# Last norm without turning back: squares summed during the second MLP, the factor in PSUM, the result stored with features on the partitions

## The chip, the cores and the metric

The kernel runs on one core of a Trainium2 chip. The metric is the device time of one execution in microseconds (us), from the start to the end of the program on that core. Of several executions the median counts. Below, TensorE is PE, VectorE is DVE, ScalarE is ACT, GpSimd is POOL and SyncE is SP.

## The reference

A trunk of two layers (an even mixer and an odd mixer, each followed by an MLP) over 1024 prompt tokens and 64 sample tokens, 1024 features, all in float32. What matters here is the last MLP and what follows it:

```python
def rmsnorm(x, w):
    xf = x.astype(jnp.float32)
    y = xf * lax.rsqrt(jnp.mean(xf * xf, axis=-1, keepdims=True) + EPS)
    return (y * w.astype(jnp.float32)).astype(x.dtype)

def sq_relu_mlp(h, w_up, w_down):
    a = jax.nn.relu(h @ w_up)
    return (a * a) @ w_down
...
        xp = xp + sq_relu_mlp(rmsnorm(xp, norm_mlp[layer]), w_up[layer], w_down[layer])
        xs = xs + sq_relu_mlp(rmsnorm(xs, norm_mlp[layer]), w_up[layer], w_down[layer])
...
    y_prompt = rmsnorm(xp, norm_final)
    y_sample = rmsnorm(xs, norm_final)
```

## The kernel before

The residual `xT` lives in SBUF for the whole program with the features on the partitions: `[128, 8, 1088]`, eight feature blocks `k` of 128, and 1088 tokens (1024 prompt, 64 sample) along the free dimension. The program is a row of stages: `load`, the even mixer's stages, `mlp0`, the odd mixer's stages, `mlp1`, `store`. Inside a stage each engine has its own list of instructions, in the order in which the code writes them, and the engines wait for one another only through semaphores. Between two stages all engines meet at a barrier, so nothing of a stage starts before every engine has ended the stage before.

An MLP stage has an up part and a down part. The down part has 16 units `v` (4 blocks of the hidden dimension times 4 groups of two feature blocks), each of 7 products (steps), with numbers up to `STEPS`. For each step ACT rounds a weight tile to its high part (`w_high`), POOL takes the low part (`w_low`), PE multiplies, and DVE adds the product onto `xT` (`down_add`). The last 28 steps are the last block; its group `g` finishes feature blocks `2g` and `2g + 1` of `xT`.

`mlp_stage` takes an argument `following`: the weights that the next stage wants first. In `mlp0` it is set. Then ACT and DVE also do, within the last 28 steps, what `SquaresAhead` holds: ACT squares the finished feature blocks 0 to 6 one by one (`square`, line 285), and DVE adds them up into `acc` (`add`, line 291), so that the next norm needs only the square of block 7. Block 6 is squared after the very last `down_add` and then added, before the stage ends. In `mlp1` `following` is `None`, and none of this is done. POOL has two inputs in SBUF in each of its subtractions, and so has DVE in the `add`.

`store_stage` turns the residual back and norms it, tile by tile, nine tiles of 128 tokens (the last of 64), through four PSUM tiles `tp` and four slots of `y`:

* PE transposes the eight feature blocks of a tile into `tp` (line 189); from tile 4 on it waits until DVE has emptied the slot.
* ACT squares the tile and sums along the features (line 200), then takes the root (line 202, `Sqrt`, one table load ahead of the first).
* DVE takes the reciprocal (line 211), and multiplies the tile in PSUM by it and by the weight row (line 215), into `y`. From tile 4 on it waits until the slot's DMA has landed.
* SP first brings the weight row, repeated over all partitions, then stores each tile (line 224), 4 KB per token, contiguous in memory. At the end it waits for all stores.

Of the kernel before, what the change touches and what calls it, by code (L numbers as in the profile page):

```python
# [32 lines left out]

CHUNKS = [(0, 384), (384, 352), (736, 352)]
NC = len(CHUNKS)
# [4 lines left out]
LAT = KV_LORA + ROPE  # L40
# [123 lines left out]

def store_stage(nc, K):


    with Stage(nc, "store") as s:
        y, sq = s.sb("y", [P, 4, D]), s.sb("sq", [P, D])
        mean, root, rstd = s.sb("mean", [P, 9]), s.sb("root", [P, 9]), s.sb("rstd", [P, 9])  # L170
        weight = s.sb("weight", [P, D])
        tp = [s.ps(f"tp{i}", [P, D]) for i in range(4)]
        weight_in = s.sem("weight_in")
        turned, squared, rooted, inverted, normed = (s.sem(n) for n in ("turned", "squared", "rooted", "inverted", "normed"))
        y_out = [s.sem(f"y_out{i}") for i in range(4)]
        block = s.block()
        yp, ys = K.y_prompt, K.y_sample
        TILES = 9

        def rows(tile):  # L180
            return P if tile < 8 else NS

        @block.tensor
        def _(pe):
            for tile in range(TILES):
                if tile >= 4:
                    pe.wait_ge(normed, tile - 3)
                for k in range(KD):
                    last = pe.transpose(tp[tile % 4][0:rows(tile), k * P:(k + 1) * P],  # L189
                                        K.xT[:, k, tile * P:tile * P + rows(tile)], K.ident[:])  # L190
                last.then_inc(turned, 1)

        @block.scalar
        def _(act):
            for tile in range(TILES):
                n = rows(tile)
                act.wait_ge(turned, tile + 1)
                if tile:
                    act.wait_ge(squared, tile)
                act.activation(sq[0:n], tp[tile % 4][0:n], ACT.Square, accum_out=mean[0:n, tile:tile + 1]).then_inc(squared, 1)  # L200
                act.wait_ge(squared, tile + 1)
                act.activation(root[0:n, tile:tile + 1], mean[0:n, tile:tile + 1], ACT.Sqrt, scale=1.0 / D,  # L202
                               bias=K.eps[0:n, 0:1]).then_inc(rooted, 1)

        @block.vector
        def _(dve):
            dve.wait_ge(weight_in, 16)
            for tile in range(TILES):
                n = rows(tile)
                dve.wait_ge(rooted, tile + 1)  # L210
                dve.reciprocal(rstd[0:n, tile:tile + 1], root[0:n, tile:tile + 1]).then_inc(inverted, 1)  # L211
                dve.wait_ge(inverted, tile + 1)
                if tile >= 4:
                    dve.wait_ge(y_out[tile % 4], 16 * (tile // 4))  # L214
                dve.scalar_tensor_tensor(out=y[0:n, tile % 4, :], in0=tp[tile % 4][0:n], scalar=rstd[0:n, tile:tile + 1],  # L215
                                         in1=weight[0:n, :], op0=ALU.mult, op1=ALU.mult).then_inc(normed, 1)

        @block.sync
        def _(sp):
            sp.dma_start(weight[:], K.norm_final.rearrange("(a d) -> a d", a=1).broadcast_to([P, D])).then_inc(weight_in, 16)  # L220
            for tile in range(TILES):
                sp.wait_ge(normed, tile + 1)
                dst = yp[tile * P:(tile + 1) * P, :] if tile < 8 else ys
                sp.dma_start(dst, y[0:rows(tile), tile % 4, :]).then_inc(y_out[tile % 4], 16)
            for i in range(4):
                sp.wait_ge(y_out[i], 16 * ((TILES + 3 - i) // 4))


class Norm:
# [155 lines left out]
def mlp_stage(nc, K, name, norm, w_up, w_down, following):  # L385
# [35 lines left out]
    with Stage(nc, name) as s:  # L421
# [25 lines left out]
        block = s.block()  # L447
# [179 lines left out]
        def _(act):  # L627
# [117 lines left out]
            for i in range(FIRST - SLOTS_UP + 1, STEPS + 1):  # L745
                if i in copies:
                    copy(*copies[i])
                for m, j in squares.get(i, []):
                    square(m, j)
                if i == FIRST - 1:  # L750
                    x_high(4)
                for j in highs.get(i, []):
                    w_high(j)
                for b, n in forms_at.get(i, []):
                    a_high(b, n)
                if following is not None and i > STEPS - GROUPS * N and (i - STEPS_UP) % N == 0:
# [83 lines left out]
        def _(dve):  # L840
# [144 lines left out]
            for i in range(FIRST + 1, STEPS + 1):  # L985
# [17 lines left out]
                for b, n, k in lows.get(i, []):  # L1003
                    a_low(b, n, k)
                squares_in = {9: 1, 16: 2, 19: 3, 23: 4, 26: 5}
                if following is not None and i - (STEPS - GROUPS * N) in squares_in:
                    ahead.add(dve, squares_in[i - (STEPS - GROUPS * N)])
            if following is not None:
                ahead.add(dve, KD - 2)

        @block.tensor
        def _(pe):
# [3088 lines left out]
def program(nc, K):  # L4101
    with ExitStack() as stack:
        def keep(name, shape, dt=F32):
            return stack.enter_context(nc.sbuf_tensor(name, shape, dt))

        K.xT = keep("xT", [P, KD, T])
        K.ident, K.ones = keep("ident", [P, P]), keep("ones", [P, P])
        K.norms, K.eps = keep("norms", [P, 4, KD]), keep("eps", [P, 1])
        K.first, K.acc = keep("first", [P, KD * P]), keep("acc", [P, T])
        def columns(w):  # L4110
            return w[:, 0:P].rearrange("(k p) n -> p k n", p=P)
# [46 lines left out]
    return rows.reshape(T, KD, P).transpose(2, 1, 0)  # L4158


def norm_columns(norm_mix, norm_mlp):
    return np.stack([norm_mix[0], norm_mlp[0], norm_mix[1], norm_mlp[1]]).reshape(4, KD, P).transpose(2, 0, 1)


OUTPUTS = dict(y_prompt=(1, SEQ, D), y_sample=(NB, TS, D), mla_rows_prompt=(1, 1, SEQ, LAT),
               mla_rows_sample=(1, NB, TS, LAT), hgrn_state_prompt=(1, 1, HEADS, P, P),
               hgrn_state_sample=(1, NB, HEADS, P, P), gla_state_prompt=(1, 1, HEADS, P, 2 * P),
               gla_state_sample=(1, NB, HEADS, P, 2 * P))
# [2 lines left out]
def bind(nc, a, o):  # L4171

    K = Kit()
# [17 lines left out]
    K.y_prompt, K.y_sample = o["y_prompt"][0], o["y_sample"].rearrange("b t d -> (b t) d")  # L4191
# [21 lines left out]
```

## Time and profile before

| what | value |
|---|---|
| median of 3 runs | 3063.89 us |
| lowest and highest of the 3 runs | 3062.39 us, 3070.06 us |
| the profiled execution, its own time | 3069.54 us |
| the profiled execution, its span | 3067.8 us |
| PE busy | 2965.6 us (97%) |
| PEld busy (weight loads) | 2749.4 us (90%) |
| DVE, ACT, POOL busy | 1624.0, 1264.4, 1635.5 us |

The span reaches from the first to the last instruction in the trace. The execution's own time is 1.74 us longer than the span, and that rest lies around it. Times in rows of the trace are us from the span's start. Busy time says how long an engine had an instruction under way. It says nothing of who waits for it.

### The profile page before, as it was taken

The page shows a single profiled execution, that of the slowest core. Times are in us where ns is not written, and L with a number is a line of the kernel's source. Part 1 is how long each engine was busy: PE and PEld are TensorE (multiplying, and loading weights), DVE is VectorE, ACT ScalarE, POOL GpSimd, SP SyncE. Part 2 cuts the span into 40 slices and gives each one's busy share as a digit, 9 for nine tenths or more (in the row PEclk, how much of TensorE's full clock was granted, in tenths as well). Part 3 has the DMA queues.
Part 4 walks back from the last instruction along what each step waited for, and adds up shares of the span by engine and source line. Part 5 has one row for each costly group of instructions (what it writes and reads, how often), then busy time and mean ns, then how long its engine had stood idle before and what let it go on. Part 6 is the DMA issues. An engine that isn't in the chain of part 4 may idle for free. (4 is left out here: it accounts for less than half of the span.)

```text
span 3067.8 us, 55744 instructions
## 1 busy us (share of the span) xinstructions
PE 2965.6 (97%) x22693; PEld 2749.4 (90%) x22693; DVE 1624.0 (53%) x2245; ACT 1264.4 (41%) x2182; POOL 1635.5 (53%) x1372
## 2 busy tenths in 40 slices
PE   8999999999999999998999989999999999989998
PEld 7998667777777999998999979998899999989998
DVE  3222365566554375447666626643545654476665
ACT  3211435665554344344444343322444333344443
POOL 1112103455441158778999714741111687789994
PEclk9999999999999999999999999999999999999999
DMA  5122205666663234445443134667631444454432
GB/s 182 42 85 79 71 15 183 206 226 233 214 247 112 56 108 152 131 150 202 154 144 136 50 125 139 231 226 261 223 121 50 140 147 133 154 199 142 148 137 80
DMA packets 297917, 447.44 MB, mean 146 GB/s; under 512 B 18528, under 2 KB 195616, under 8 KB 297536
## 3 DMA queue, kind: packets, MB, share of 16 engines
q1 hardware_dynamic: 276928, 352.95, 34.2%
q0 software_dynamic: 19872, 88.62, 8.3%
q8 instruction: 182, 2.98, 0.4%
q10 hardware_dynamic: 864, 2.31, 0.2%
q14 instruction: 71, 0.58, 0.1%
HBM read 318.47 MB, written 125.35 MB: 145 GB/s over the span
## 5 line engine op out<-in xcount | busy, mean ns | idle before, releaser
L112 PE MATMUL mlp_X<-mlp_f_hi,mlp_w_hi 128*128 128x272 f32 x1968 | 569.1, 289 | 13.5 <-DVE xT L924 11.6
L113 PE MATMUL mlp_X<-mlp_f_lo,mlp_w_hi 128*128 128x272 f32 x1968 | 569.3, 289 | 0.0
L114 PE MATMUL mlp_X<-mlp_f_hi,mlp_w_lo 128*128 128x272 f32 x1968 | 568.5, 289 | 0.0
L768 POOL TENSOR_TENSOR mlp_w_lo<-mlp_raw,mlp_w_hi 128x256 fp32r<-128x256 f32 (+1 forms) x348 | 345.4, 999 | 161.8 <-ACT mlp_w_hi L652 120.5
L112 PEld LDWEIGHTS mlp_X<-mlp_f_hi,mlp_w_hi 128*128 128x128 f32 x1968 | 371.8, 189 | 16.0 <-DVE xT L924 13.9
L113 PEld LDWEIGHTS mlp_X<-mlp_f_lo,mlp_w_hi 128*128 128x128 f32 x1968 | 372.3, 189 | 0.0
L114 PEld LDWEIGHTS mlp_X<-mlp_f_hi,mlp_w_lo 128*128 128x128 f32 x1968 | 372.1, 189 | 0.0
L768 POOL TENSOR_TENSOR mlp_w_lo<-mlp_sums,mlp_w_hi 128x256 fp32r<-128x256 f32 (+1 forms) x276 | 299.4, 1085 | 14.7 <-ACT mlp_w_hi L652 11.4
L112 PE MATMUL mlp_Z<-mlp_f_hi,mlp_w_hi 128*128 128x272 f32 x976 | 281.5, 288 | 3.9 <-ACT mlp_ev L691 2.3
L113 PE MATMUL mlp_Z<-mlp_f_lo,mlp_w_hi 128*128 128x272 f32 x976 | 281.4, 288 | 0.0
L114 PE MATMUL mlp_Z<-mlp_f_hi,mlp_w_lo 128*128 128x272 f32 x976 | 281.0, 288 | 0.0
L924 DVE TENSOR_TENSOR xT<-xT,mlp_X 128x544 f32<-128x544 f32 x256 | 184.1, 719 | 141.3 <-PE mlp_X L114 139.6
L652 ACT ACTIVATE mlp_w_hi<-mlp_raw 128x256 fp32r<-128x256 f32 (+1 forms) x340 | 158.7, 468 | 205.8 <-PE mlp_X L114 125.8
L652 ACT ACTIVATE mlp_w_hi<-mlp_sums 128x256 fp32r<-128x256 f32 (+1 forms) x276 | 130.1, 480 | 231.3 <-POOL mlp_sums L768 134.5
L112 PEld LDWEIGHTS mlp_Z<-mlp_f_hi,mlp_w_hi 128*128 128x128 f32 x976 | 183.5, 188 | 5.5 <-ACT mlp_ev L691 2.7
L112 PE MATMUL odd_bank<-odd_x_hi,odd_w_hi 128*128 128x352 f32 (+1 forms) x552 | 181.7, 329 | 5.5 <-POOL odd_w_lo L2983 5.5
L113 PEld LDWEIGHTS mlp_Z<-mlp_f_lo,mlp_w_hi 128*128 128x128 f32 x976 | 183.8, 188 | 0.0
L114 PEld LDWEIGHTS mlp_Z<-mlp_f_hi,mlp_w_lo 128*128 128x128 f32 x976 | 183.6, 188 | 0.0
L114 PE MATMUL odd_bank<-odd_x_hi,odd_w_lo 128*128 128x352 f32 (+1 forms) x552 | 180.8, 328 | 0.0
L113 PE MATMUL odd_bank<-odd_x_lo,odd_w_hi 128*128 128x352 f32 (+1 forms) x552 | 180.8, 328 | 0.0
L112 PE MATMUL even_bank<-even_x_hi,even_w_hi 128*128 128x352 f32 (+1 forms) x504 | 166.2, 330 | 0.0
L114 PE MATMUL even_bank<-even_x_hi,even_w_lo 128*128 128x352 f32 (+1 forms) x504 | 164.7, 327 | 0.0
(573 smaller groups left out, 7551.1 us busy)
## 6 DMA issues: line engine op xcount, KB each, us to landing
hidden<-mlp_ev SPq DMA_DIRECT2D x224, 272.0 KB, 2.3
mlp_f_lo_plain<-hidden SPq DMA_DIRECT2D x112, 544.0 KB, 5.2
mlp_raw<-in_w_down SPq DMA_DIRECT2D x64, 512.0 KB
mlp_raw<-in_w_up SPq DMA_DIRECT2D x48, 512.0 KB
projections<-odd_zout SPq DMA_DIRECT2D x24, 544.0 KB, 4.2
forms<-gla_f SPq DMA_DIRECT2D x20, 544.0 KB
projections<-even_zout SPq DMA_DIRECT2D x16, 544.0 KB
first<-in_w_up SPq DMA_DIRECT2D x16, 512.0 KB, 4.5
```

Of the source, the lines that this page charges most:

```text
L112: pe.matmul(out, w_hi, x_hi, start=first, stop=False, skip_group_check=onto)
L113: pe.matmul(out, w_hi, x_lo, start=False, stop=False, skip_group_check=onto)
L114: return pe.matmul(out, w_lo, x_hi, start=False, stop=last, skip_group_check=onto)
L652: act.activation(slot(i)[0], src, ACT.Copy).then_inc(whi_done, 1)
L768: pool.tensor_tensor(to, x, y, op).then_inc(done_by, 1)
L924: dve.tensor_tensor(dst, dst, read_x(bank), ALU.add).then_inc(added, 1)
```

## The change

The last norm is done in the layout in which the residual lies. Three parts:

* In `mlp1` too, ACT squares feature blocks 0 to 6 within the last 28 steps and DVE adds them into `acc`, by the code that `mlp0` already runs. The tests for `following` around these lines are gone.
* `store_stage` works on three chunks of tokens (`CHUNKS`: 384, 352, 352). ACT squares block 7. PE sums over the partitions by a product with a matrix of ones, once on `acc` and once on the square of block 7, onto the same PSUM bank. ACT forms the factor as exp(-0.5 ln(mean + eps)) and writes it into a PSUM bank. DVE multiplies each of the 8 feature blocks of a chunk by the factor and by the weight column, and SP stores two blocks at a time.
* The weight of the last norm comes in with the other norms' columns (`K.norms` is 5 x 8 wide instead of 4 x 8, which moves what lies behind it in SBUF by 32 bytes). The result is stored as `[128, 8, 1088]`, and is brought into the reference's shape outside the device.

```diff
 def store_stage(nc, K):
+    FINAL = 4
...
+        y, sq, logs = s.sb("y", [P, KD, T]), s.sb("sq", [P, T]), s.sb("logs", [P, T])
+        mean, rstd = [s.ps(f"mean{c}", [P, 512]) for c in range(NC)], [s.ps(f"rstd{c}", [P, 512]) for c in range(NC)]
...
+        @block.scalar
+        def _(act):
+            for t0, tn in CHUNKS:
+                act.activation(sq[:, t0:t0 + tn], K.xT[:, KD - 1, t0:t0 + tn], ACT.Square).then_inc(squared, 1)
+            for c, (t0, tn) in enumerate(CHUNKS):
+                act.wait_ge(mean_in, c + 1)
+                act.activation(logs[:, t0:t0 + tn], mean[c][:, 0:tn], ACT.Ln, scale=1.0 / D, bias=K.eps[:, 0:1]).then_inc(logged, 1)
+                act.wait_ge(logged, c + 1)
+                act.activation(rstd[c][:, 0:tn], logs[:, t0:t0 + tn], ACT.Exp, scale=-0.5).then_inc(rstd_ready, 1)
...
         @block.tensor
         def _(pe):
-            for tile in range(TILES):
-                if tile >= 4:
-                    pe.wait_ge(normed, tile - 3)
-                for k in range(KD):
-                    last = pe.transpose(tp[tile % 4][0:rows(tile), k * P:(k + 1) * P],
-                                        K.xT[:, k, tile * P:tile * P + rows(tile)], K.ident[:])
-                last.then_inc(turned, 1)
...
+            for c, (t0, tn) in enumerate(CHUNKS):
+                pe.matmul(mean[c][:, 0:tn], K.ones[:], K.acc[:, t0:t0 + tn], start=True, stop=False)
+            for c, (t0, tn) in enumerate(CHUNKS):
+                pe.wait_ge(squared, c + 1)
+                pe.matmul(mean[c][:, 0:tn], K.ones[:], sq[:, t0:t0 + tn], start=False, stop=True).then_inc(mean_in, 1)
...
         @block.vector
         def _(dve):
...
+            for c, (t0, tn) in enumerate(CHUNKS):
+                dve.wait_ge(rstd_ready, c + 1)
+                for k in range(KD):
+                    dve.scalar_tensor_tensor(out=y[:, k, t0:t0 + tn], in0=K.xT[:, k, t0:t0 + tn], scalar=K.norms[:, FINAL, k:k + 1],
+                                             in1=rstd[c][:, 0:tn], op0=ALU.mult, op1=ALU.mult).then_inc(normed, 1)
 
         @block.sync
         def _(sp):
...
+            for c, (t0, tn) in enumerate(CHUNKS):
+                for k in range(0, KD, 2):
+                    sp.wait_ge(normed, KD * c + k + 2)
+                    sp.dma_start(K.y_turned[:, k:k + 2, t0:t0 + tn], y[:, k:k + 2, t0:t0 + tn]).then_inc(y_out, 16)
+            sp.wait_ge(y_out, 16 * NC * KD // 2)
...
-                if following is not None and i > STEPS - GROUPS * N and (i - STEPS_UP) % N == 0:
+                if i > STEPS - GROUPS * N and (i - STEPS_UP) % N == 0:
...
-                if following is not None and i - (STEPS - GROUPS * N) in squares_in:
+                if i - (STEPS - GROUPS * N) in squares_in:
                     ahead.add(dve, squares_in[i - (STEPS - GROUPS * N)])
-            if following is not None:
-                ahead.add(dve, KD - 2)
+            ahead.add(dve, KD - 2)
...
-        K.norms, K.eps = keep("norms", [P, 4, KD]), keep("eps", [P, 1])
+        K.norms, K.eps = keep("norms", [P, 5, KD]), keep("eps", [P, 1])
```

Line numbers after the change are lower by 17 from the MLP on, so line 268 of the changed kernel is line 285 of the one before, line 274 is 291, and line 907 is 924.

ACT, from the last weight tiles of `mlp1` to the end of the program. Before:

```order
L652 ACTIVATE mlp_w_hi<-mlp_raw 128x256
L74 UNCONDITIONAL_BRANCH
L193 UNCONDITIONAL_BRANCH
L200 ACTIVATE store_sq,store_mean<-store_tp 128x1024
L202 ACT_TABLE_LOAD
L202 ACTIVATE store_root<-store_mean,eps 128x1
L200 ACTIVATE store_sq,store_mean<-store_tp 128x1024
L202 ACTIVATE store_root<-store_mean,eps 128x1
```

The same place after the change:

```order
L635 ACTIVATE mlp_w_hi<-mlp_raw 128x256
L268 ACTIVATE mlp_ev<-xT 128x1088 x3
L74 UNCONDITIONAL_BRANCH
L177 UNCONDITIONAL_BRANCH
L180 ACTIVATE store_sq<-xT 128x384
L180 ACTIVATE store_sq<-xT 128x352 x2
L183 ACT_TABLE_LOAD
L183 ACTIVATE store_logs<-store_mean,eps 128x384
L185 ACT_TABLE_LOAD
L185 ACTIVATE store_rstd<-store_logs 128x384
L183 ACT_TABLE_LOAD
L183 ACTIVATE store_logs<-store_mean,eps 128x352
```

Three squares (of blocks 4, 5 and 6) now stand between the last weight tile and the end of the stage, and in the last stage each logarithm and each exponential has a table load ahead of it, six in all, where there was one.

DVE, the end of `mlp1` and the last stage. Before, one reciprocal and one wide product per tile, nine times:

```order
L924 TENSOR_TENSOR xT<-xT,mlp_X 128x544
L74 UNCONDITIONAL_BRANCH
L205 UNCONDITIONAL_BRANCH
L211 RECIPROCAL store_rstd<-store_root 128x1
L215 SCALAR_TENSOR_TENSOR store_y<-store_tp,store_rstd,store_weight 128x1024
```

After the change:

```order
L274 TENSOR_TENSOR acc<-acc,mlp_ev 128x1088
L907 TENSOR_TENSOR xT<-xT,mlp_Z 128x544
L907 TENSOR_TENSOR xT<-xT,mlp_X 128x544
L274 TENSOR_TENSOR acc<-acc,mlp_ev 128x1088
L74 UNCONDITIONAL_BRANCH
L195 UNCONDITIONAL_BRANCH
L200 SCALAR_TENSOR_TENSOR store_y<-xT,norms,store_rstd 128x384 x8
L200 SCALAR_TENSOR_TENSOR store_y<-xT,norms,store_rstd 128x352 x16
```

One sum of squares now stands behind the last addition onto `xT`, and the last stage has 24 narrower products instead of nine wide ones and nine reciprocals.

## Rows read from the trace of the kernel before

**Rows 1.** The page: span, and busy time with share and instructions.

```profile
span 3067.8 us, 55744 instructions
PE 2965.6 (97%) x22693; PEld 2749.4 (90%) x22693; DVE 1624.0 (53%) x2245; ACT 1264.4 (41%) x2182; POOL 1635.5 (53%) x1372
```

**Rows 2.** Chain that ended last, last 22 us: start, duration, what.

```profile
3046.14 1.08 PE store_tp L189 x8
...
3054.35 5.14 DMA out_y_prompt<-store_y
```

**Rows 3.** Timeline of DVE, last stage and the step before it.

```profile
3044.09 0.72 DVE L924 TENSOR_TENSOR xT<-xT,mlp_X 128x544 f32<-128x544 f32 x1 [0.79 <-PE mlp_X L114]
...
3050.26 1.28 DVE L215 SCALAR_TENSOR_TENSOR store_y<-store_tp,store_rstd,store_weight 128x1024 f32<-128x1024 f32 x1
...
3062.36 1.27 DVE L215 SCALAR_TENSOR_TENSOR store_y<-store_tp,store_rstd,store_weight 64x1024 f32<-64x1024 f32 x1
```

**Rows 4.** Timeline of DVE, last steps of `mlp0`, then one row in `mlp1`.

```profile
1730.78 0.72 DVE L924 TENSOR_TENSOR xT<-xT,mlp_X 128x544 f32<-128x544 f32 x1 [0.79 <-PE mlp_X L114]
...
1732.93 1.70 DVE L291 TENSOR_TENSOR acc<-acc,mlp_ev 128x1088 f32<-128x1088 f32 x1
...
1761.62 0.72 DVE L924 TENSOR_TENSOR xT<-xT,mlp_X 128x544 f32<-128x544 f32 x1 [0.46 <-PE mlp_X L114]
1763.51 1.29 DVE L291 TENSOR_TENSOR acc<-acc,mlp_ev 128x1088 f32<-128x1088 f32 x1 [1.18 <-ACT mlp_ev L285]
...
3013.88 0.72 DVE L924 TENSOR_TENSOR xT<-xT,mlp_X 128x544 f32<-128x544 f32 x1 [0.79 <-PE mlp_X L114]
```

**Rows 5.** Timeline of POOL, `mlp0`, while DVE adds the first square.

```profile
1733.45 1.79 POOL L768 TENSOR_TENSOR mlp_w_lo<-mlp_sums,mlp_w_hi 128x256 fp32r<-128x256 f32 x1
```

**Rows 6.** Timeline of ACT and of PE behind `mlp0`'s end.

```profile
1765.99 0.63 ACT L319 ACTIVATE odd_w_hi<-first 128x512 fp32r<-128x512 f32 x1 [2.51 <-PEq L76]
...
1766.16 3.75 PE L121 MATMUL odd_sum<-ident 128*128 128x128 f32 x16 [3.69 <-PEq L76]
```

**Rows 7.** Windows: busy by engine, granted clock (PEclk), DMA share, GB/s.

```profile
1766.10:1769.50 3.40, 3.34 (x16) 3.37 (x17) 2.45 (x3) 3.40 (x5) 0.54 (x2) 0.50 0.56 127
```

**Rows 8.** Timeline of PE and ACT, first norm of the program.

```profile
37.98 3.52 PE L260 MATMUL even_sum<-acc,ones 128*128 128x512 f32 x4 [1.92 <-DVE acc L291]
...
39.83 0.69 ACT L268 ACTIVATE even_rstd<-even_sum,eps 128x512 f32<-128x512 f32 x1 [1.30 <-PE even_sum L260]
41.53 0.69 ACT L268 ACTIVATE even_rstd<-even_sum,eps 128x512 f32<-128x512 f32 x1 [1.02 <-PE even_sum L260]
...
43.68 1.28 ACT L271 ACT_TABLE_LOAD   x1
44.97 1.11 ACT L271 ACTIVATE even_rstd<-even_rstd 128x1088 f32<-128x1088 f32 x1
```

**Rows 9.** Timeline of PE, the norm behind `mlp0`.

```profile
1784.22 1.88 PE L260 MATMUL odd_sum<-acc,ones 128*128 128x512 f32 x4
```

**Rows 10.** Groups by shape, ACT then DVE: busy us, mean ns of one.

```profile
L2855 ACT ACTIVATE gla_f<-odd_sum,odd_bias 128x384 f32<-128x384 f32 x4 | 2.3, 580 | 14.5 <-PE odd_sum L3050 14.4
...
L3571 DVE SCALAR_TENSOR_TENSOR gla_s<-gla_s,gla_last_dec,gla_R 128x256 f32<-128x256 f32 x32 | 14.0, 477 | 6.6 <-PE gla_R L3401 4.8
...
L300 DVE SCALAR_TENSOR_TENSOR even_x_lo<-xT,norms,even_x_hi 128x1088 fp32r<-128x1088 f32 x8 | 10.4, 1348 | 4.6 <-ACT even_x_hi L297 4.6
```

**Rows 11.** Timeline of DVE: runs of like instructions without a pause.

```profile
25.73 2.61 DVE L300 SCALAR_TENSOR_TENSOR even_x_lo<-xT,norms,even_x_hi 128x1088 fp32r<-128x1088 f32 x2
...
46.12 2.75 DVE L1287 TENSOR_TENSOR even_zout<-even_bank,even_rstd 128x384 f32<-128x384 f32 x6 [8.20 <-ACT even_rstd L271]
```

**Rows 12.** Window as in rows 7: store of latent rows, 1280 bytes each.

```profile
367.00:368.00 1.00, 0.98 (x4) 0.50 (x4) 0.89 (x3) 0.00 (x0) 0.80 (x2) 0.50 1.05 392
```

**Rows 13.** DMA view, 14 to 26 us: GB/s in 40 slices, the load under way.

```profile
GB/s 337 261 365 396 258 240 260 199 250 259 283 285 290 290 294 290 287 268 85 9 0 0 0 0 0 0 0 0 0 0 0 0 0 0 0 0 0 0 0 0
...
first<-in_w_in_even SPq DMA_DIRECT2D x1, 512.0 KB
```

More of the change, by code:

```diff
@@ L165, in store_stage @@
 def store_stage(nc, K):
+    FINAL = 4
     with Stage(nc, "store") as s:
[L169 to L175, printed above, removed]
@@ L176, in store_stage @@
-        block = s.block()
[L177 to L181, printed above, removed]
+        y, sq, logs = s.sb("y", [P, KD, T]), s.sb("sq", [P, T]), s.sb("logs", [P, T])
+        mean, rstd = [s.ps(f"mean{c}", [P, 512]) for c in range(NC)], [s.ps(f"rstd{c}", [P, 512]) for c in range(NC)]
+        squared, mean_in, logged, rstd_ready, normed = (s.sem(n) for n in (
+            "squared", "mean_in", "logged", "rstd_ready", "normed"))
@@ new lines, in store_stage @@
+        y_out = s.sem("y_out")
+        block = s.block()
+        @block.scalar
[7 more added lines that the diff above has]
+                act.activation(rstd[c][:, 0:tn], logs[:, t0:t0 + tn], ACT.Exp, scale=-0.5).then_inc(rstd_ready, 1)
@@ L183, in _ @@
         @block.tensor
         def _(pe):
-            for tile in range(TILES):
-                if tile >= 4:
-                    pe.wait_ge(normed, tile - 3)
-                for k in range(KD):
-                    last = pe.transpose(tp[tile % 4][0:rows(tile), k * P:(k + 1) * P],
-                                        K.xT[:, k, tile * P:tile * P + rows(tile)], K.ident[:])
-                last.then_inc(turned, 1)
[L193 to L203, printed above, removed]
+            for c, (t0, tn) in enumerate(CHUNKS):
+                pe.matmul(mean[c][:, 0:tn], K.ones[:], K.acc[:, t0:t0 + tn], start=True, stop=False)
@@ L205, in _ @@
+            for c, (t0, tn) in enumerate(CHUNKS):
+                pe.wait_ge(squared, c + 1)
+                pe.matmul(mean[c][:, 0:tn], K.ones[:], sq[:, t0:t0 + tn], start=False, stop=True).then_inc(mean_in, 1)
         @block.vector
         def _(dve):
[L207 to L216, printed above, removed]
+            for c, (t0, tn) in enumerate(CHUNKS):
[3 more added lines that the diff above has]
+                                             in1=rstd[c][:, 0:tn], op0=ALU.mult, op1=ALU.mult).then_inc(normed, 1)
@@ L218, in _ @@
         @block.sync
         def _(sp):
[L220 to L226, printed above, removed]
+            for c, (t0, tn) in enumerate(CHUNKS):
+                for k in range(0, KD, 2):
+                    sp.wait_ge(normed, KD * c + k + 2)
+                    sp.dma_start(K.y_turned[:, k:k + 2, t0:t0 + tn], y[:, k:k + 2, t0:t0 + tn]).then_inc(y_out, 16)
@@ L4158, in turned_tokens, with norm_columns @@
     return rows.reshape(T, KD, P).transpose(2, 1, 0)
-def norm_columns(norm_mix, norm_mlp):
-    return np.stack([norm_mix[0], norm_mlp[0], norm_mix[1], norm_mlp[1]]).reshape(4, KD, P).transpose(2, 0, 1)
-OUTPUTS = dict(y_prompt=(1, SEQ, D), y_sample=(NB, TS, D), mla_rows_prompt=(1, 1, SEQ, LAT),
+def norm_columns(norm_mix, norm_mlp, norm_final):
+    return np.stack([norm_mix[0], norm_mlp[0], norm_mix[1], norm_mlp[1], norm_final]).reshape(5, KD, P).transpose(2, 0, 1)
+OUTPUTS = dict(y_turned=(P, KD, T), mla_rows_prompt=(1, 1, SEQ, LAT),
                mla_rows_sample=(1, NB, TS, LAT), hgrn_state_prompt=(1, 1, HEADS, P, P),
@@ L4190, in bind @@
     K.x_save = nc.dram_tensor("residual", [P, KD, T], F32, kind="Internal").ap()
-    K.y_prompt, K.y_sample = o["y_prompt"][0], o["y_sample"].rearrange("b t d -> (b t) d")
+    K.y_turned = o["y_turned"]
     K.rows_prompt = o["mla_rows_prompt"][0, 0]
@@ L4205 @@
         **inputs, **constants(), "x_turned": turned_tokens(inputs["x_prompt"], inputs["x_sample"]),
-        "c_norms": norm_columns(inputs["norm_mix"], inputs["norm_mlp"])}.items()}
+        "c_norms": norm_columns(inputs["norm_mix"], inputs["norm_mlp"], inputs["norm_final"])}.items()}
     a = {n[3:]: nc.dram_tensor(n, x.shape, mybir.dt.from_np(x.dtype), kind="ExternalInput").ap()
@@ L4211 @@
     result = run_bass_kernel_spmd(nc, [arrays], core_ids=[0]).results[0]
-    return tuple(result[f"out_{n}"] for n in OUTPUTS)
+    rest = {n: result[f"out_{n}"] for n in OUTPUTS}
+    y = rest.pop("y_turned").transpose(2, 1, 0).reshape(T, D)
+    return (np.ascontiguousarray(y[0:SEQ]).reshape(1, SEQ, D), np.ascontiguousarray(y[SEQ:T]).reshape(NB, TS, D), *rest.values())
```

## The prediction

> **What bounds the kernel now.** I read the page first. PE is busy for 2965.6 of 3067.8 us [rows 1], so nothing that the change touches on other engines matters where PE has work. The one place with little PE work is the end. So the next view was the chain of what ended last, over the last 22 us. PE's transposes stand in it only once, at 3046.14. Behind them come ACT's square and root, and then DVE's products and one store of 5.14 us [rows 2]. The reader is to see that the last stage is a chain through four engines, with DVE and the stores as its long part.
>
> The timeline of DVE gives the marks that I count from. The last addition onto `xT` ends at 3044.09 + 0.72 = 3044.81. Call this moment E. The first product starts at 3050.26 (E + 5.45), the last one ends at 3062.36 + 1.27 = 3063.63 (E + 18.82) [rows 3]. The span ends 4.17 us later [rows 1]. So the whole tail behind E is 23.0 us, 0.75% of the span. This is all that the new last stage could ever save. A change of more than 0.3% (9.2 us), which is about what a measurement of this kernel can tell from no change, needs 40% of it.
>
> **The squares in the second MLP.** The trace holds the same code in `mlp0`. From the addition at 1730.78, just ahead of the first square, to the last one at 1761.62 it took 30.84 us. The same 20 steps of `mlp1` without the squares took 3044.09 - 3013.88 = 30.21 us [rows 3, 4]. So E moves by **+0.63 us**. The loss has a place: DVE's first sum of squares takes 1.70 us, and POOL's subtraction that starts beside it takes 1.79 us [rows 4, 5], though it is no wider than the others. The low part of a weight is then late for PE. The other squares and sums, 6 of ACT and 5 of DVE, lie beside PE's products and cost nothing more: ACT is busy 41% and DVE 53% of the span [rows 1]. Without that cover each sum would cost its 1.3 to 1.7 us.
>
> Block 6 has no cover. Its square waits for the last addition, its sum for the square, and the barrier for both. In `mlp0` the last addition ends at 1761.62 + 0.72 = 1762.34, the sum starts at 1763.51 and takes 1.29 [rows 4], ACT starts the next stage at 1765.99 and PE at 1766.16 [rows 6]. So ACT starts at E + 3.65 and PE at E + **3.82**. Before, PE started at 3046.14 [rows 2], which is E + 1.33.
>
> **The sum over the features.** The PE rests 3.69 us behind `mlp0`, and when it comes back the granted clock is 0.50, the 1.2 GHz level [rows 6, 7]. The rest behind `mlp1` will be as long, by the same code. Before, PE was back at E + 1.33. So I take the product with ones at the low clock. In the first norm of the program ACT's logarithms start 41.53 - 39.83 = 1.70 us apart for 512 columns, which is 3.32 ns per column, and the first starts 1.85 us behind PE's start, so 0.15 us is lag [rows 8]. The first chunk is complete after all 1088 columns of `acc` and 384 of the square: 1472 x 3.32 ns + 0.15 = **5.03 us**. ACT's three squares of block 7 take at most 0.58 each and are hidden by this, as is the first table load.
>
> **The factor.** A logarithm from PSUM on 384 columns takes 0.58 [rows 10], and I take the exponential at the same price. Between them the program order shows a table load: 1.28, from 43.68 to 44.96, and the exponential starts at 44.97 [rows 8]. Sum **2.44 us**. Each further chunk needs two loads and two functions on ACT, 2 x 1.28 + 2 x 0.58 = 3.72 us, less than DVE needs for a chunk (4.3, below). So only the first chunk's factor is on the path. The Trainium skill, page "ScalarE: Activation LUTs", section "Table sets: the hidden batching unit", says that logarithm and exponential share a set, so that one load serves both. By that rule the factor would take 1.16 us and the sum at the end would be 1.3 us lower. The program order shows six loads, so I don't use it.
>
> **The products.** The nearest row has the very kinds of operands (SBUF, a scalar by pointer, PSUM): 477 ns for 256 columns. The same instruction on 1088 columns of SBUF takes 1348 ns [rows 10]. Between them lie 1.047 ns per column, so 384 columns take 611 ns and 352 take 578. All 24, one after another with no overlap, would be 14.1 us: the upper bound. Back to back they overlap: two of 1088 columns take 2.61 instead of 2.70 us [rows 11], 0.09 each, so 14.1 - 23 x 0.09 = **12.1 us**, and this I take. The lower bound are six plain additions from PSUM on the same widths, in 2.75 us [rows 11]: four such runs are 11.0 us.
>
> **The stores.** 4.46 MB in 12.1 us ask for 368 GB/s. Rows are now 1536 or 1408 bytes instead of 4096. A store of 1280-byte rows ran at 392 GB/s [rows 12], so the stores keep up. No slot is used twice, so DVE never waits for one; before, the store of 5.14 us stood in the chain for that reason [rows 2]. Behind the last product the old 4.17 us remain, and the last store is 360 KB instead of 262 KB, 0.25 us at 392 GB/s: **4.42 us**. The 512 KB weight load goes away, hidden before and worth nothing.
>
> **Sum.** The last product ends at E + 3.82 + 5.03 + 2.44 + 12.1 = E + 23.4, where it was E + 18.82: +4.6. With +0.63 for E and +0.25 for the store that is **+5.5 us**. The profiled execution (3069.54) would become 3075.0. It lies 5.65 us above the median of the runs shown, and nothing in the tail explains this, so I set the difference on the median: 3063.9 + 5.5 = **3069.4 us**. What is saved (transposes, slots, nine reciprocals) is paid for by 2.5 us more ahead of the barrier, a cold PE and more instructions on DVE.
>
> **Rivals.**
> * *PE comes back at full clock.* Then 1024 columns take at most 1.88 us [rows 9], the 1472 columns 2.70, and the sum is 2.2 us lower: +3.3, **3067.2**. Against it speaks that the same rest ended at 0.50 in `mlp0` [rows 7].
> * *The stores are the bound.* The lowest steady rate that I find for a load by rows of 512 bytes is about 290 GB/s [rows 13]. At that rate 4.46 MB take 15.4 us instead of 12.1: +8.8, **3072.7**. The row at 392 GB/s speaks against it.
> * *ACT's switching becomes the bound, and the kernel is slower.* Place: the two loads per chunk. If a switch cost 1.28 + x, the last factor would be ready at E + 11.3 + x + 2 (3.72 + 2x), the last chunk's products (3.9) follow, and the whole is +4.8 + 5x. At twice the row, x = 1.28, it is +11.2, **3075.1**. It passes 0.3% when a switch costs 2.2 us. Against it: the row of the load has 1.28, and the exponential starts 0.01 us behind it [rows 8]. The Trainium skill, page "ScalarE: Activation LUTs", section "What ACT_TABLE_LOAD costs", has a drain of about 1.38 us beside each load, 2.66 us per switch. By that rule, which speaks against this change, the whole would be +11.7 us; the trace of before doesn't show the drain.
> * *The squares cost more under this MLP than under the first.* A loss of 4.3 us instead of 0.63 would make it slower by 0.3%. Same code, same steps, so nothing but another phase between POOL and DVE could do it.
> * *The 32 bytes by which all that lies behind the norms' columns in SBUF moves change some transfer or operand.* No row shows such an effect or excludes it. I give it either sign.
>
> **Chances.** My forecast, +3 to +8 us: 0.66. Full clock: 0.11. Stores: 0.08. Switching: 0.05. Dearer squares: 0.04. The shift: 0.02 to either side, and 0.02 for faster by something unnamed. Slower by over 0.3% holds the switching, the dearer squares, one side of the shift and a quarter of the stores' case: 0.13. Faster by over 0.3% holds the other side and part of the unnamed: 0.03, since the lowest sum that rows allow (full clock, products at 11.0) is still +2.2. The rest, 0.84, is within 0.3%. Range: the low end is that +2.2 less the scatter of runs (the lowest run is 1.5 below the median, a new median may be 3 off): 3063. The high end has the upper products (+2.0) and the slow stores (+3.3) on top, 3074.7, and the scatter upward (the highest run is 6.2 above the median), of which I take half: 3078.
>
> **What would show it.** In the profile after: two additions of 1088 columns with POOL beside them at about 1.7 us in `mlp1`'s end. DVE's last instruction of `mlp1` 2.46 us behind its last addition onto `xT`. PE's products with ones at a granted clock of 0.50, and ACT's first logarithm some 8.9 us behind E. Loads of 1.28 without gaps. DVE's first product at E + 11.3, 24 of them in 12.1 us with no wait between chunks, a span's end 4.4 us behind the last. I am wrong in the size if DVE waits for ACT between chunks or if the last store lands late, and wrong in kind if the steady part of `mlp0` or `mlp1` changes its 1.51 us per step.

## The result, and the profile after

The changed kernel takes 3073.38 us (median of 12 runs, 3070.79 to 3076.55). The kernel before, run beside it on the same chip, takes 3066.61 us (median of 12, 3060.80 to 3070.85). The ratio is 1.0023, with a 95% interval of 1.0014 to 1.0031. So it is slower by 6.8 us, and by 4.3 to 9.5 us if the interval is taken on 3066.6. The forecast was +5.5 us and no change beyond 0.3%, with 3069.4 us for the time itself and a range from 3063 to 3078. Of the 4.0 us by which the time missed, 2.7 come from the kernel before: its median was 3063.89 us in the 3 runs that the forecast started from, and is 3066.61 in 12.

The page of the changed kernel, its first lines, answers to [rows 1]:

```profile
span 3070.5 us, 55628 instructions
PE 2958.6 (96%) x22633; PEld 2741.2 (89%) x22633; DVE 1639.1 (53%) x2257; ACT 1271.7 (41%) x2176; POOL 1637.0 (53%) x1372
```

Nothing is to be seen there except 7 us less of PE (the transposes are gone) and 15 us more of DVE (the sums of squares and narrower products). The question is where the engines wait. The chain of what ended last, from the start of the last stage (start, duration, what), answers to [rows 2]:

```profile
3047.64 3.19 PE store_mean L190 x6
3050.83 1.23 PE store_mean L193 x2
...
3052.08 0.58 ACT store_logs L183
...
3052.68 1.28 ACT L185
...
3053.97 0.50 ACT store_rstd L185
...
3054.50 7.73 DVE store_y L200 x15
...
3062.72 3.93 DVE store_y L200 x8
```

The chain is the one that the sum was built from: PE's products with ones, logarithm, table load, exponential, then DVE. The timeline of DVE gives the two marks around it, and answers to [rows 3] and [rows 4]:

```profile
3012.42 0.72 DVE L907 TENSOR_TENSOR xT<-xT,mlp_X 128x544 f32<-128x544 f32 x1 [0.79 <-PE mlp_X L114]
...
3014.57 1.70 DVE L274 TENSOR_TENSOR acc<-acc,mlp_ev 128x1088 f32<-128x1088 f32 x1
...
3018.76 0.72 DVE L907 TENSOR_TENSOR xT<-xT,mlp_X 128x544 f32<-128x544 f32 x1 [1.03 <-PE mlp_X L114]
...
3024.80 0.72 DVE L907 TENSOR_TENSOR xT<-xT,mlp_Y 128x544 f32<-128x544 f32 x1 [0.79 <-PE mlp_Y L114]
3025.43 1.70 DVE L274 TENSOR_TENSOR acc<-acc,mlp_ev 128x1088 f32<-128x1088 f32 x1
...
3029.64 0.72 DVE L907 TENSOR_TENSOR xT<-xT,mlp_X 128x544 f32<-128x544 f32 x1 [1.05 <-PE mlp_X L114]
3030.28 1.80 DVE L274 TENSOR_TENSOR acc<-acc,mlp_ev 128x1088 f32<-128x1088 f32 x1
...
3043.23 0.72 DVE L907 TENSOR_TENSOR xT<-xT,mlp_X 128x544 f32<-128x544 f32 x1 [0.47 <-PE mlp_X L114]
3045.12 1.29 DVE L274 TENSOR_TENSOR acc<-acc,mlp_ev 128x1088 f32<-128x1088 f32 x1 [1.18 <-ACT mlp_ev L268]
3054.50 12.15 DVE L200 SCALAR_TENSOR_TENSOR store_y<-xT,norms,store_rstd 128x384 f32<-128x384 f32 x24 [8.08 <-ACT store_rstd L185]
```

The last addition onto `xT` ends at 3043.95 (E). The 24 products stand as one merged row of 12.15 us, so DVE never waited between chunks. From E to the end of the span it is 3070.5 - 3043.95 = 26.55 us, where it was 22.99. Where a kernel was profiled twice, this part differed by 0.04 to 0.36 us, apart from the clock (below). Over the four kernels with the old last stage it goes from 22.33 to 22.99 us, together with DVE's one wait for a store, which goes from 0.37 to 1.03 us. So the change costs 3.6 us in the tail against the profile of before, and 3.3 to 4.2 us over all the pairs. The whole time scatters by several us. So the experiments are read by this tail first, and by the medians second.

POOL is again held up beside the first sum of squares, as in [rows 5], and once more beside the second, from 3025.94, for 1.79 us:

```profile
3015.07 1.80 POOL L751 TENSOR_TENSOR mlp_w_lo<-mlp_sums,mlp_w_hi 128x256 fp32r<-128x256 f32 x1
3016.83 0.73 POOL L751 TENSOR_TENSOR mlp_sums<-mlp_raw,mlp_sums 128x256 f32<-128x256 f32 x1
```

### The profile page after: what moved, and what is told of

Its sections match the earlier page's. It is cut to its first block and busy times, and to the rows that moved or that the text cites. A ratio compares the mean times of both kernels' runs of the same rounds, so it can differ in the third digit from the quotient of the medians.

```text
span 3070.5 us, 55628 instructions
## 1 busy us (share of the span) xinstructions
PE 2958.6 (96%) x22633; PEld 2741.2 (89%) x22633; DVE 1639.1 (53%) x2257; ACT 1271.7 (41%) x2176; POOL 1637.0 (53%) x1372
```

## The experiments

Marks behind E, in us, from the profile of each run. "20 steps" is the time from the start of the 21st last addition to the start of the last one, which holds the squares where a kernel has them. A ratio compares a kernel with the kernel before, run beside it. squares_only, shift_only, warm_pe and block6_to_pe were measured on one chip, shift_again, shift_64, changed_unshifted and packed_unshifted on a second, the rest of the experiments on a third. changed_again and half_products were executed once, so they have no ratio.

| run | 20 steps | first product | last product ends | span ends | ratio to before, 95% interval |
|---|---|---|---|---|---|
| before | 30.21 | 5.45 | 18.82 | 22.99 | |
| changed | 30.81 | 10.55 | 22.70 | 26.55 | 1.0023 [1.0014, 1.0031] |
| changed_again | 30.80 | 10.31 | 22.47 | 26.33 | |
| squares_only | 30.62 | 8.47 | 21.59 | 25.67 | 1.0013 [1.0003, 1.0022] |
| shift_only | 30.20 | 5.46 | 18.59 | 22.69 | 1.0011 [1.0001, 1.0021] |
| shift_again | 30.20 | 5.45 | 18.17 | 22.33 | 0.9996 [0.9987, 1.0004] |
| shift_64 | 30.21 | 5.46 | 18.55 | 22.67 | 1.0001 [0.9992, 1.0009] |
| warm_pe | 30.51 | 8.86 | 21.02 | 24.91 | 1.0024 [1.0013, 1.0035] |
| block6_to_pe | 30.82 | 7.53 | 19.69 | 23.56 | 1.0019 [1.0008, 1.0030] |
| changed_unshifted | 30.87 | 8.94 | 21.10 | 24.96 | 1.0020 [1.0011, 1.0029] |
| packed_unshifted | 30.82 | 6.18 | 18.33 | 22.19 | 1.0005 [0.9995, 1.0015] |
| packed_again | 30.82 | 6.18 | 18.33 | 22.23 | 1.0002 [0.9991, 1.0014] |
| split_ends | 30.51 | 6.18 | 18.34 | 22.17 | 0.9994 [0.9986, 1.0003] |
| half_products | 30.80 | 6.18 | 15.44 | 21.78 | |

### squares_only: the old last stage, the squares in the second MLP

```diff
-                if following is not None and i > STEPS - GROUPS * N and (i - STEPS_UP) % N == 0:
+                if i > STEPS - GROUPS * N and (i - STEPS_UP) % N == 0:
...
-                if following is not None and i - (STEPS - GROUPS * N) in squares_in:
+                if i - (STEPS - GROUPS * N) in squares_in:
...
-            if following is not None:
-                ahead.add(dve, KD - 2)
+            ahead.add(dve, KD - 2)
```

> The kernel before with only the squares and their sums in the second MLP, the old last stage kept (the sums are not used). Theory A, the chain at the end sets everything: the last addition onto xT comes 0.6 us later over 20 steps (30.8 us instead of 30.2), the stage ends 2.5 us later because the square and the sum of block 6 stand behind it, so the time from the last addition to the end of the span is 23.0 + 2.5 = 25.5 us, perhaps plus up to 2 us if PE comes back at half clock for its transposes; in all +3 to +5 us. Theory B, the squares do not matter and the new last stage is what costs: 23.0 us from the last addition to the end, and no difference to before.

The tail is 25.67 us, 2.7 longer than before, and the 20 steps take 0.4 us more. The ratio gives +4.0 us (0.9 to 6.7). So the squares cost 3.1 us in the trace by themselves, although six of the seven are hidden. The cost is block 6, which has nothing to hide it: its square and sum stand between E and the barrier. PE pays a little more for its rest: its first 32 transposes took 5.35 us, and 3.68 in the kernel before. PE's row in this run (the view ends ahead of the 32nd), and the windows (columns as in [rows 7]) that show the clock:

```profile
3047.92 5.24 PE L189 MATMUL store_tp<-ident,xT 128*128 128x128 f32 x31 [3.55 <-PEq L76]
```

```profile
3047.90:3050.50 2.60, 2.58 (x14) 2.60 (x15) 0.00 (x0) 0.83 (x1) 0.00 (x0) 0.55 0.55 173
3050.50:3053.30 2.80, 2.77 (x20) 2.53 (x19) 0.76 (x2) 2.77 (x6) 0.00 (x0) 0.81 0.08 29
```

### shift_only, shift_again and shift_64: only the addresses

```diff
-        K.norms, K.eps = keep("norms", [P, 4, KD]), keep("eps", [P, 1])
+        K.norms, K.eps = keep("norms", [P, 5, KD]), keep("eps", [P, 1])
```

(shift_64 has 6 in place of 5. Both load five norms instead of four.)

> The kernel before with only the wider block of norm columns (5 instead of 4), which moves everything behind it in SBUF by 32 bytes. Theory A (the chain at the end): no difference, within 0.1%, and 23.0 us from the last addition to the end. Theory C (part of the 6.8 us between the medians comes from the moved addresses): 1 to 4 us slower than before, spread over the MLP steps, with the same tail.

The tail did not grow, but the interval lay above 1 (+3.4 us). The changed kernel, too, was 2.6 us further above before than its trace explains (6.8 against 3.6 in the tail and 0.6 in the MLP). So theory C, that the moved addresses cost a few us everywhere, had to be tested.

> shift_only once more, for its scatter. Theory C: again 3 to 5 us above before. Theory A: within 1 us of before, and the first result was chance.

> The kernel before with the block of norm columns 6 wide, which moves what lies behind it by 64 bytes. If what costs in shift_only is that the addresses fall on odd multiples of 32 bytes, this one is level with before. If any move costs, it is 3 to 5 us slower. If no move costs (theory A), it is level too, and so is shift_again.

The very same kernel came out at 0.9996 the second time, below 1, and the 64-byte move at 1.0001. So one kernel, measured twice in 11 and 12 runs, differed by 0.15% (4.6 us). That is more than the half width of either interval (0.10% and 0.09%). The second measurement was on another chip, so whether the difference is chance or belongs to the chip isn't known. In neither does the tail show a cost of the move.

### changed_unshifted: the changed kernel without the move

```diff
-        K.norms, K.eps = keep("norms", [P, 5, KD]), keep("eps", [P, 1])
+        K.norms, K.eps = keep("norms", [P, 4, KD]), keep("eps", [P, 1])
...
+            sp.dma_start(weight[:], K.c_norms[:, FINAL, :]).then_inc(weight_in, 16)
```

> The changed kernel with the norms' columns 4 wide again, so that nothing in SBUF moves against before; the last norm's column comes in at the start of the last stage, hidden by the 10 us ahead of the first product. Theory A (only the chain at the end): the same as the changed kernel, 7 to 8 us above before, tail of 26.6 us. Theory C (the move of 32 bytes costs 3 to 5 us, since shift_only lay 3 to 5 us above before with an unchanged tail): 3 to 5 us faster than the changed kernel, so 4 us above before, which is what the tail alone explains (3.6 + 0.6).

(DVE takes the column from `weight` in place of `K.norms`.) It is 6.1 us above before (3.4 to 8.9), on the chip on which shift_again and shift_64 were level. So the loss is there without the move, and taking it away gave nothing back that the medians can show. It showed something else. Its tail is 24.96 us, and not the 26.55 of the changed kernel, which theory A expected again. In this execution PE came back after its rest of 3.56 us at the full clock. The same windows, ahead of the stage and in it, in this run:

```profile
3047.64:3051.30 3.66, 0.13 (x2) 0.01 (x1) 1.29 (x1) 1.11 (x1) 0.00 (x0) 1.00 0.00 0
3051.30:3053.30 2.00, 1.98 (x7) 1.31 (x8) 0.00 (x0) 1.98 (x4) 0.00 (x0) 1.00 0.05 6
3053.30:3055.30 2.00, 1.92 (x7) 0.88 (x5) 0.00 (x0) 1.80 (x3) 0.00 (x0) 1.00 0.00 0
```

and in the changed kernel:

```profile
3043.95:3047.60 3.65, 0.13 (x2) 0.00 (x0) 1.29 (x1) 1.11 (x1) 0.00 (x0) 1.00 0.00 0
3047.60:3050.00 2.40, 2.36 (x5) 1.43 (x6) 0.00 (x0) 2.37 (x4) 0.00 (x0) 0.67 0.03 7
3050.00:3052.00 2.00, 2.00 (x5) 1.13 (x4) 0.00 (x0) 0.21 (x1) 0.00 (x0) 0.54 0.00 0
3052.00:3053.20 1.20, 1.20 (x5) 0.45 (x3) 0.00 (x0) 1.10 (x2) 0.00 (x0) 1.00 0.00 0
```

The column before the last two is the granted clock: 1.00 throughout in the first, and 0.67 and 0.54 in the second, a mean over the 2.4 and the 1.2 GHz levels. The rest ahead of it was the same.

### warm_pe: more filling work for PE, and changed_again

```diff
-            keep_running(pe, K, X[UNITS % 2][:, 0, :], 4)
+            keep_running(pe, K, X[UNITS % 2][:, 0, :], 4 if following is not None else 12)
```

> The changed kernel, with 12 instead of 4 filling products of PE at the end of the second MLP, so that PE rests only about 1.4 us ahead of the last stage. Theory A: the granted clock stays at 1.0, the products with ones for the first chunk take 2.7 to 2.9 us instead of 4.4, and the time from the last addition to the end falls from 26.6 to about 25.0 us. If PE's clock is not what sets this piece, ACT's squares and its table load are: then it falls by less than 0.5 us.

PE rested 1.77 us and kept its clock, in the one execution that was profiled. The window of the products with ones in this run:

```profile
3035.50:3038.00 2.50, 2.42 (x8) 1.63 (x9) 0.00 (x0) 2.43 (x4) 0.00 (x0) 1.00 0.03 7
```

The 1088 columns of `acc` took 2.07 us instead of 3.19, the first logarithm started at E + 6.44 instead of E + 8.13, and the tail is 24.91 us, 1.6 less, as theory A said. The wait of ACT for PE fell to 0.18 us: ACT's squares and first table load end at E + 6.26, so a still faster PE could give 0.2 us at most. The median does not show it (1.0024, 1.0013 to 1.0035), since 1.6 us is less than half the width of its interval (3.4 us).

> The changed kernel once more, for the clock at which PE comes back after its rest of 3.6 us. The tail is either near 26.6 us (low clock) or near 25.0 us (full clock, as the unshifted one showed).

The second profile of the changed kernel has the low clock again, with a tail of 26.33 us.

Four profiles are few for a clock that comes out either way. Each of the 14 profiles holds a second such place, behind `mlp0`, where all kernels run the same code: PE rests 3.69 or 3.70 us and then does the same 16 small products. They took 3.75 us at a granted clock of 0.50 in seven profiles (before, changed, changed_again, shift_only, shift_64, block6_to_pe, half_products), 2.02 us at 1.00 in three (shift_again, warm_pe, changed_unshifted), and 2.70 to 3.54 us in the other four, where the clock fell on the way. One kernel executed twice, shift_only and then shift_again, shows both:

```profile
1764.08 3.75 PE L121 MATMUL odd_sum<-ident 128*128 128x128 f32 x16 [3.69 <-PEq L76]
1763.65 2.02 PE L121 MATMUL odd_sum<-ident 128*128 128x128 f32 x16 [3.69 <-PEq L76]
```

So behind a rest of this length the clock does differ between executions of one kernel. The forecast's argument from [rows 7], one execution, could not tell this.

### block6_to_pe: block 6 squared in the last stage

```diff
-                    for k in range(2 * g, min(2 * g + 2, KD - 1)):
+                    for k in range(2 * g, min(2 * g + 2, KD - (1 if following is not None else 2))):
...
-                act.activation(sq[:, t0:t0 + tn], K.xT[:, KD - 1, t0:t0 + tn], ACT.Square).then_inc(squared, 1)
+                for j in range(2):
+                    act.activation(sq[:, j, t0:t0 + tn], K.xT[:, KD - 2 + j, t0:t0 + tn], ACT.Square).then_inc(squared, 1)
```

> The changed kernel, but block 6 is squared in the last stage beside block 7 and summed by PE, so that no square and no sum stand behind the last addition in the second MLP. Theory A: the barrier comes 2.5 us earlier, PE rests only 1.3 us and keeps its clock, 1088 + 2 x 384 columns take 3.4 us, the first factor is ready 3.2 to 3.6 us earlier, and the time from the last addition to the end falls from 26.6 to 23.0 to 23.4 us, level with before (23.0). A rival: ACT's six squares (2.5 us) and the table load behind them (1.3) then set the first logarithm at 5.0 us behind the last addition, which gives the same 23.3 us, and the trace tells the two apart by what ACT waits for. Against both: if the stores are what ends the span, less than half of this comes through.

PE rested 1.20 us and kept its clock. The tail is 23.56 us: 3.0 of the 3.6 us that the change had added are gone. ACT's timeline in this run tells which of the two readings holds:

```profile
3042.35 2.48 ACT L181 ACTIVATE store_sq<-xT 128x384 f32<-128x384 f32 x6 [9.58 <-PEq L76]
3044.85 1.28 ACT L184 ACT_TABLE_LOAD   x1
3046.14 0.58 ACT L184 ACTIVATE store_logs<-store_mean,eps 128x384 f32<-128x384 f32 x1
```

The logarithm has no wait in front of it. It starts as the table load ends, at E + 5.10. So ACT sets this piece here, by its six squares and the load, and no longer PE.

### packed_unshifted, packed_again and split_ends: the version meant to be the best

On top of block6_to_pe and changed_unshifted:

```diff
+            if following is None:
+                act.activation(spare[:], K.ones[:, 0:1], ACT.Ln)
...
             for c, (t0, tn) in enumerate(CHUNKS):
                 pe.matmul(mean[c][:, 0:tn], K.ones[:], K.acc[:, t0:t0 + tn], start=True, stop=False)
-            for c, (t0, tn) in enumerate(CHUNKS):
                 for j in range(2):
```

> A version meant to be the best: unshifted, block 6 summed by PE in the last stage, PE's products chunk by chunk, and the table of the logarithm loaded by one small activation at the end of the second MLP, where ACT is idle. Theory A: first logarithm at 3.7 us behind the last addition (after ACT's six squares), first product at 6.1, the last product ends at 18.3, the span 22.1 to 22.3 us behind the last addition, against 23.0 before; with the 0.6 us that the squares cost in the MLP, level with before within 1 us. If the stores and not the products end the span, 22.5 to 23.

> packed_unshifted once more, for its scatter: within 3 us of the kernel before, tail of 22.2 us.

```profile
3036.85 1.28 ACT L754 ACT_TABLE_LOAD   x1
...
3046.42 2.48 ACT L182 ACTIVATE store_sq<-xT 128x384 f32<-128x384 f32 x6 [8.07 <-PEq L76]
3048.81 0.56 ACT L185 ACTIVATE store_logs<-store_mean,eps 128x384 f32<-128x384 f32 x1
```

The table load moves to E - 8.26, where ACT is idle. The first logarithm starts at E + 3.70, right behind the squares and with no load ahead of it, the first product at E + 6.18, and the tails are 22.19 and 22.23 us, 0.1 to 0.8 shorter than those with the old last stage (22.33 to 22.99). PE's new order was not tested apart from the load. With the 0.6 us in the MLP this is level, and so are the ratios. It undoes the loss of the change, and gains nothing on the kernel before.

split_ends gives the first two and the last two feature blocks a store of their own:

```diff
+                runs = [1, 1, 2, 2, 2] if c == 0 else [2, 2, 2, 1, 1] if c == NC - 1 else [2] * 4
```

> packed_unshifted, with the first and the last two feature blocks each stored by a DMA of its own, so the first store starts 0.5 us earlier and the last one is half as long. Theory: the tail falls by 0.3 to 0.6 us, to 21.6 to 21.9 us; two more DMAs cost nothing. If the stores are one stream that ends late because of its rate, the earlier start gives the gain; if each completion costs its own fixed time, nothing is gained. In the median, level with the kernel before.

The tail stays at 22.17 us. The theory of an earlier start falls. The DMA view of this run, from 3040 to 3064.5 us, shows what became of the start:

```profile
GB/s 0 0 0 0 0 0 0 20 1 0 0 0 0 0 0 0 234 359 63 364 356 369 361 356 387 375 386 386 377 398 333 333 340 336 340 340 331 166 0 0
```

Behind the first small stores the rate drops to 63 GB/s for a slice of 0.61 us, and what the earlier start had gained is lost again. Why it drops, for want of a finished block or by a fixed time of each store, was not told apart. The ratio of 0.9994 (0.9986 to 1.0003) is not told from no change.

### half_products: do the products or the stores set the end?

```diff
-                for k in range(KD):
+                for k in range(0, KD, 2):
```

> packed_unshifted, with DVE computing only every second feature block in the last stage (the others are cleared to zero by GpSimd in its idle time, so half of the last norm's result is left out); the same bytes are stored by the same twelve DMAs. If the products set the last 12 us, the tail falls from 22.2 us by about 6 to 16 us. If the stores do, it falls by less than 1.5 us, and the stores run on at 340 to 370 GB/s. From the rates in the trace of packed_unshifted (335 to 345 GB/s for the rows of 1408 bytes, while DVE makes 357 GB/s) I expect the two limits close together: 4.46 MB in about 12.6 us.

DVE's timeline in this run shows the gaps that it now has, and the DMA view from 3044 to 3068 us (GB/s in 40 slices) what the stores make of them:

```profile
3052.30 2.19 DVE L209 SCALAR_TENSOR_TENSOR store_y<-xT,store_weight,store_rstd 128x384 f32<-128x384 f32 x4 [6.18 <-ACT store_rstd L187]
3055.86 2.06 DVE L209 SCALAR_TENSOR_TENSOR store_y<-xT,store_weight,store_rstd 128x352 f32<-128x352 f32 x4 [1.37 <-ACT store_rstd L187]
3059.50 2.06 DVE L209 SCALAR_TENSOR_TENSOR store_y<-xT,store_weight,store_rstd 128x352 f32<-128x352 f32 x4 [1.59 <-ACT store_rstd L187]
```

```profile
GB/s 0 0 0 0 0 0 0 21 0 0 0 0 0 0 0 0 174 366 356 379 341 376 353 373 375 376 401 378 376 397 350 338 336 336 340 336 343 31 0 0
```

DVE is done 2.9 us earlier (E + 15.44), and the span ends only 0.4 us earlier. Had the products set the end, it would have come as far behind the last one as in the packed version, 3.86 us, at about E + 19.3; it came at E + 21.78. The stores run without a pause, at 341 to 401 GB/s and then at 336 to 343. So the stream of stores alone needs almost the whole of this time in the packed version. The 0.4 us are no measure of what faster products would give, since the first store could also start 0.5 us earlier here. The sums say that the two are of nearly the same length: 4.46 MB need about 12.3 us at the mean of these rates (361 GB/s), and DVE needs 12.15. That split_ends gained nothing by a shorter last store fits this.

## Why the prediction was right, point by point

**E moves by 0.63 us.** Measured: 30.81 - 30.21 = 0.60. The nine other profiles of kernels with the squares lie between 30.51 and 30.87, the three others without them at 30.20 and 30.21. The size is right. The place is only half of it: the prediction had the whole loss beside the first sum, and the other sums at nothing. From 3012.42 to 3018.76 four steps lose 0.30 us on 1.51 us per step, and from 3024.80 to 3029.64 three steps lose 0.31, beside the second sum; `mlp0` of the kernel before has the same two losses. The third sum (1.80 us) costs nothing. In warm_pe and split_ends POOL's subtraction started 0.1 us behind the first sum in place of 0.5, the sum took 1.31 and 1.29 us in place of 1.70, and the 20 steps took 30.51 us, one loss fewer. So the cost hangs on the phase between POOL and DVE. No run set this phase on purpose.

**PE starts at E + 3.82.** Measured: 3047.64, E + 3.69. Right. squares_only shows the same start (3047.92, E + 3.69) with the old last stage, and block6_to_pe takes it back.

**The product with ones, 5.03 us, at the low clock.** Measured: 3052.08 - 3047.64 = 4.44. This is the term that was mis-sized. The prediction had the whole product at 0.50. The clock did fall in this execution, but not at once (0.67 and then 0.54 as means), and in the same code of changed_unshifted it did not fall at all: 2.75 us there (E + 3.68 to E + 6.43). Forecast and first rival are both real, and behind `mlp0` one kernel shows both in two executions. A chance of 0.11 for the full clock was low: it came in one of four profiles after this rest, and in three of 14 behind `mlp0`. The difference is worth 1.7 us here and 1.6 us of tail, where the rival had 2.2, since the fallen clock costs 4.44 us and not 5.03.

**The factor, 2.44 us.** Measured: 3054.50 - 3052.08 = 2.42, with loads of 1.28 us, and all six loads are in the trace. The rival of a dearer switch is out: the exponential starts 0.01 us behind its load, and the logarithm of the second chunk 0.02 us behind its own. The drain of about 1.38 us that the Trainium skill gives for each switch (page "ScalarE: Activation LUTs", section "What ACT_TABLE_LOAD costs") is not seen: from one activation's end to the next one's start there are 1.31 or 1.32 us at five switches in this stage. Behind the first load ACT waits for PE.

```profile
3052.08 0.58 ACT L183 ACTIVATE store_logs<-store_mean,eps 128x384 f32<-128x384 f32 x1 [1.87 <-PE store_mean L193]
3052.68 1.28 ACT L185 ACT_TABLE_LOAD   x1
3053.97 0.49 ACT L185 ACTIVATE store_rstd<-store_logs 128x384 f32<-128x384 f32 x1
3054.48 1.28 ACT L183 ACT_TABLE_LOAD   x1
3055.78 0.56 ACT L183 ACTIVATE store_logs<-store_mean,eps 128x352 f32<-128x352 f32 x1
```

**The products, 12.1 us.** Measured: 12.15. One product takes 614 ns on 384 columns and 572 ns on 352, where the two rows gave 611 and 578, so it is not luck.

**The stores keep up, and 4.42 us remain behind the last product.** Measured: 3070.5 - 3066.65 = 3.85. The size was near, the reason was not. The stores do not have room to spare: half_products shows that they alone need as long as the products. The row at 392 GB/s was one window of 1 us. The whole stream has a mean of 361 GB/s in half_products, with some 340 GB/s for about the last chunk. The rival "the stores are the bound" is thus half true: by this mean the stores need 0.2 us more than the products, where the rival had 3.3.

**The sum.** By the trace the change costs 3.56 us in the tail and 0.60 in the MLP, 4.2 us, where the steps gave 5.5. Two of the terms were too high, the product with ones by 0.6 us and the piece behind the last product by 0.6. (Three slips in the working change nothing: 1472 x 3.32 ns + 0.15 is 5.04 us, the switching rival comes to +4.7 + 5x, and beside the first sum four others have cover, not five.) The measured 6.8 us (4.3 to 9.5) lie closer to the forecast than to this better account, and that is luck. 2.6 us of the median are not explained. Nor is this the only such case: changed_unshifted measures 6.1 us (3.4 to 8.9) where its trace gives 2.6, warm_pe 7.4 (4.0 to 10.7) where it gives 2.2, and block6_to_pe 5.8 (2.5 to 9.2) where it gives 1.2. Each trace lies below the low end of its interval. The address move is not needed for it, since changed_unshifted has none. Part of it can be the scatter by which one kernel differed from itself (4.6 us between shift_only and shift_again): warm_pe and block6_to_pe were measured beside the same runs of the kernel before as shift_only, which lay 3.4 us above them with no cause in its trace. That does not cover changed_unshifted, which was measured beside the same runs as shift_again. The cause stays open, and nothing about it is shown.

**The squares of the second MLP.** The dearest part of the change is the one that looked hidden. Seven squares move ahead of the last barrier, six find cover, but for 0.6 us, and the seventh does not. It costs 2.4 us by itself (PE starts at E + 3.69, where it started at E + 1.33), and the longer rest that it gives PE costs up to 1.6 us more. block6_to_pe and the packed version give both back.

## What to carry to other kernels

When work is moved ahead of a barrier, look at the last piece that depends on the last result: everything before it may be free, and it alone is paid in full, with what a longer rest can do to PE's clock on top. One profile can't say which clock comes behind such a rest: look at a second execution. Build the price of a tail from rows with the same kinds of operands, and read an experiment of a few us by the distance between two marks of the profile. The ratio of one kernel, measured twice, differed here by 0.15%, and an interval of 0.1% from the first measurement alone would have sent the search after an address effect that neither the second one nor any trace shows.

## What had not been expected of the hardware

* After the same rest (3.55 to 3.56 us) PE came back at the full clock in one execution (granted 1.00, 1088 columns in 2.07 us) and fell to the low one in three others (3.19 and 2.88 us for the same columns in the two profiles of the changed kernel, 0.55 in squares_only). Behind `mlp0`, after 3.69 or 3.70 us, it was at the full clock in three of 14 profiles, at the low one from the start in seven, and fell on the way in four. After rests of 1.20 us (nine profiles) and of 1.77 us (warm_pe) it came back at the full clock each time.
* A sum of squares on DVE took 1.28 us in the fourth and fifth place, and 1.70 us where a subtraction of POOL began 0.5 us behind it; that subtraction took 1.79 or 1.80 us in place of 0.74. Where it began 0.1 us behind, the sum took 1.29 or 1.31 us and POOL's 1.81 or 1.82 us, and no step came late.
* The stream of stores ran at 341 to 401 GB/s while the rows were 1536 bytes and the first of 1408, and at 336 to 343 GB/s near its end, in half_products, where DVE was ahead of it.
* A small logarithm placed in an earlier stage kept its table through a barrier and six squares: the load ahead of the first real logarithm was gone (first logarithm at E + 3.70 instead of E + 5.10).
